# RWKV-7 stage: the order of the closing sums of a head pair, and two buffers for the low-rank weights

## The chip, the cores and the metric

The kernel runs on one core of a Trainium2 chip. The metric is the device time of one execution in microseconds. Lower is better. The engines named below are TensorE (PE, with PEld its weight loads), VectorE (DVE), ScalarE (ACT), GpSimd (POOL) and SyncE (SP), which here only issues DMAs.

## What is computed

One layer of a hybrid model over 640 tokens (512 latent, 128 context), width 2048: a combined input projection, an RWKV-7 branch (16 heads of 64), an HGRN2 branch, a gated merge, an output projection and 16 routed experts. The change touches the RWKV-7 branch alone. Cut to its end, per head and token:

```python
# y: sum of the two directions' scans; kd of direction d; g2: low-rank gate weights
bonus = bonus + jnp.sum(heads(r) * heads(kd) * p['rw_r_k'], axis=-1, keepdims=True) * heads(v)
...
mean = jnp.mean(y, axis=-1, keepdims=True)
var = jnp.mean(jnp.square(y - mean), axis=-1, keepdims=True)
y = ((y - mean) * lax.rsqrt(var + RW_LN_EPS)).reshape(B, T, RW_DIM) * p['rw_ln_w'] + p['rw_ln_b']
g = jax.nn.sigmoid(gd) @ p['rw_g2']
out = (y + bonus.reshape(B, T, RW_DIM)) * g
```

Before the scan each direction also needs `tanh(wd) @ rw_w2` and `ad @ rw_a2`, the other two low-rank products.

## The kernel before

`stage_rwkv` (L396) works in 8 rounds, one for each pair of heads. Two heads of 64 channels fill the 128 partitions, and the 640 tokens lie along the free axis. Everything is float32. Each engine runs an instruction list that is written out by hand; engines meet only at semaphores, written `W(name, n)` for a wait.

**TensorE** (L502 to L664) has two kinds of work. The dependent work of the round is the low-rank sums, the Gram matrices, a matrix inverse by doubling (`inverse`), the scan over 10 chunks (`scan`) and the closing sums. Between these stand pieces of an independent projection, `fill(n)`: n matmuls of 128x128 by 320 columns out of the tiles of `w_in`. In the trace one such float32 matmul is two records. A tile is 32 matmuls (`TILE`). Each round consumes 7 tiles: four gates, and then r, k and v of the next round. `first_gate(r)` = 3 + 7r is the first tile of round r, and `fill` counts matmuls over the whole stage, so the place at which a tile ends is fixed by the counts in the fills. Of the 224 matmuls of a round, 12 stand between the low-rank sums, then 80, 42 and 52 in front of the closing sums, which makes 186; the tile `first_gate(r) + 5` ends at 192. In the last round the fills run out early, and nothing stands between the closing sums.

`sums(lhsT, rhs, b)` (L521) is two matmuls, four records, into PSUM banks b and b+1. After the scan (L652 to L664) the order is: `fill(10)`, the bonus sums (banks 4, 5), the mean's sums (6, 7), `fill(8)`, the gate sums (4, 5), the variance's sums (6, 7), and a last `fill` of the 20 that are left, which ends the tile `first_gate(r) + 6`.

**ScalarE** (L723 to L737) after the scan: `ysum` out of PSUM (L728, L729, semaphore `y_taken`), `take_raw` of tile `first_gate(r) + 5` (L675, after a wait for the tile's end), the square of the centred y (L733, waits for `y_centred`), the square root (L735, waits for `var_sums`), `take_raw` of tile `first_gate(r) + 6`. The queue is in program order.

**VectorE** (L852 to L875) after the scan: the bonus products t1 (L852, L853), the final states (L858), bonus times v (L862), y less its mean (L864), then the reciprocal and the rest up to `outr` (L867 to L875, semaphore `round_done`). Then it mixes the raw r, k, v of the next round with their neighbours.

**SyncE** (L449 to L468) issues the tile loads into 3 slots; tile n waits until tile n-3 has been used. The low-rank weights of a round, 5 DMAs into `lw` (L459, L460), are issued right behind a tile's load:

```python
for n in range(TILES):
    if n >= SLOTS:
        sp.wait_ge(sem("tile_done"), n - SLOTS + 1)
    ...
    if n >= 10 and (n - 10) % 7 == 2:
        lora_weights((n - 10) // 7 + 1)
```

So the weights of round 1 stand behind the load of tile 12, those of round 2 behind that of tile 19, and so on. At the head of its round TensorE waits for them (`W("lw_in", ...)`, L624), and for `round_done` and `ln_root` of the round before.

**GpSimd** stores gates, final states and `outr`, and loads the start states of the next round once `outr` has been issued.

Of the kernel before, what the change touches and what calls it, by code (L numbers as in the profile page):

```python
# [12 lines left out]
P = 128  # L13
# [3 lines left out]
T = NS + NP  # L17
# [320 lines left out]
def stage_lora(nc, I, S):  # L338

    with ExitStack() as ctx:  # L340
        sb = lambda name, shape, dt=F32: ctx.enter_context(nc.sbuf_tensor(name, shape, dt))
        sg = lambda name: ctx.enter_context(nc.semaphore(name))
        w = S["wlora"]
        raw = sb("rawlora", [P, 3, T])
        cl = sb("clora", [P, 3])
        ps = ctx.enter_context(nc.psum_tensor("psL", [P, 8, 512], F32))
        s_p, s_raw, s_v, s_mix, s_th, s_z, s_out = map(sg, (
            "lora_projected", "lora_raw", "lora_vec", "lora_mixed", "lora_tanh", "lora_zeroed", "lora_rows"))
        block = ctx.enter_context(nc.Block())
        lora = S["lora"]  # L350

        @block.gpsimd
        def _(pool):
            nc.gpsimd.memset(S["lw"][:, :, :, :], 0.0).then_inc(s_z, 1)
            pool.wait_ge(s_z, 1)

        @block.tensor
        def _(pe):
            pe.wait_ge(S["wlora_in"], 16)
            for i in range(3):  # L360
                for h in range(2):
                    for k in range(KT):
                        mm = nc.tensor.matmul(ps[:, 2 * i + h, 0:HALF], w[:, k, i * P:(i + 1) * P],
                                              S["hT"][:, k, h * HALF:(h + 1) * HALF], start=(k == 0), stop=(k == KT - 1))
                mm.then_inc(s_p, 1)

        @block.scalar
        def _(act):
            for i in range(3):
                act.wait_ge(s_p, i + 1)  # L370
                nc.scalar.activation(as_halves(raw[:, i, :]), half_view(ps, 2 * i), ACT.Copy).then_inc(s_raw, 1)
            act.wait_ge(s_mix, 1)
            nc.scalar.activation(lora[:, 0, :], lora[:, 0, :], ACT.Tanh).then_inc(s_th, 1)
            nc.scalar.activation(lora[:, 2, :], lora[:, 2, :], ACT.Tanh, scale=0.5).then_inc(s_th, 1)

        @block.vector
        def _(dve):
            steps = [0]

            def link(ins):  # L380
                steps[0] += 1
                ins.then_inc(s_v, 1)
                dve.wait_ge(s_v, steps[0])
            t1 = S["ptab"][:, 1, :]
            link(nc.vector.tensor_tensor(cl[:, :], t1[:, MUL0:MUL0 + 3], t1[:, MUL1:MUL1 + 3], ALU.add))
            link(nc.vector.tensor_scalar(cl[:, :], cl[:, :], -1.0, 1.0, ALU.mult, ALU.add))
            for i in range(3):
                dve.wait_ge(s_raw, i + 1)
                mix_neighbours(nc, link, lora[:, i, :], raw[:, i, :], cl[:, i:i + 1], t1[:, MUL0 + i:MUL0 + i + 1],
                               t1[:, MUL1 + i:MUL1 + i + 1])  # L390
            dve.sem_inc(s_mix, 1)
            dve.wait_ge(s_th, 2)
            link(nc.vector.tensor_scalar(lora[:, 2, :], lora[:, 2, :], 0.5, 0.5, ALU.mult, ALU.add))


def stage_rwkv(nc, I, O, S):  # L396


    with ExitStack() as ctx:
# [4 lines left out]
        def sem(name):  # L404
            if name not in sems:
                sems[name] = nc.alloc_semaphore("rw_" + name)
            return sems[name]
# [17 lines left out]
        s0, sout = sb("s0", [P, 2, L]), sb("sout", [P, 2, L])  # L425
        ps = ctx.enter_context(nc.psum_tensor("psR", [P, 8, 512], F32))
        block = ctx.enter_context(nc.Block())
        g2, lora, ci = S["lw"], S["lora"], C["ci"]
        blockones = C["bd"][:, 0].rearrange("p g l -> p (g l)")

        def cols(b, n, width, at=0):
# [17 lines left out]
        @block.sync  # L449
        def _(sp):  # L450
            win = I["w_in"][0].rearrange("(k p) n -> p k n", p=P)

            def lora_weights(r):
                if r:
                    sp.wait_ge(sem("gate_sums"), r)
                    sp.wait_ge(sem("lora_sums"), 2 * r)
                for j, name in enumerate(("rw_w2", "rw_a2")):
                    for d in both:
                        sp.dma_start(g2[L * d:L * d + L, j, d, :], I[name][0, d][:, r * P:(r + 1) * P]).then_inc(sem("lw_in"), 16)  # L459
                sp.dma_start(g2[:, 2, 0, :], I["rw_g2"][0][:, r * P:(r + 1) * P]).then_inc(sem("lw_in"), 16)  # L460
            lora_weights(0)
            for n in range(TILES):
                if n >= SLOTS:
                    sp.wait_ge(sem("tile_done"), n - SLOTS + 1)
                c = tile_source(n)
                sp.dma_start(w[:, n % SLOTS, :, :], win[:, :, c:c + P]).then_inc(sem(f"w_in{n % SLOTS}"), 16)
                if n >= 10 and (n - 10) % 7 == 2:
                    lora_weights((n - 10) // 7 + 1)  # L468
# [34 lines left out]
        def _(pe):  # L503
# [117 lines left out]

            fill(3 * TILE)
            for r in range(PAIRS):
                W("lw_in", 80 * (r + 1))  # L624
                if r:
                    W("round_done", r)
                    W("ln_root", r)
                for d in both:
                    if d:
                        W("lora_taken", 4 * r + 2)  # L630
                    sums(g2[:, 0, d, :], lora[:, 0, :], 4)
                    sums(g2[:, 1, d, :], lora[:, 1, :], 6).then_inc(sem("lora_sums"), 1)
                    fill(6)
                W("lora_taken", 4 * r + 4)
                W("kk_squares", r + 1)
                sums(blockones, t3[:, :], 4).then_inc(sem("kk_sums"), 1)
                W("mixed", 3 * r + 3)
                for c in range(NCH):
                    mm = heads(ps[:, 6 + c // 8, (c % 8) * L:(c % 8 + 1) * L], mix[:, 2, c * L:(c + 1) * L], ci)
                mm.then_inc(sem("v_turned"), 1)  # L640
                fill(80)
                W("v_taken", r + 1)
                W("kk_max", r + 1)
                for d in both:
                    for k in range(1, 5):
                        W("factors", 8 * r + 4 * d + k) if k == 4 else None
                    grams(r, d)
                fill(42)
                inverse(r)
                fill(52)  # L650
                scan(r)
                fill(10)  # L652
                W("final_taken", 2 * r + 2)
                W("bonus_products", r + 1)
                sums(blockones, t1[:, :], 4).then_inc(sem("bonus_sums"), 1)
                W("y_taken", 2 * r + 2)
                sums(blockones, ysum[:, :], 6).then_inc(sem("mean_sums"), 1)
                fill(8)
                W("bonus_ready", r + 1)
                sums(g2[:, 2, 0, :], lora[:, 2, :], 4).then_inc(sem("gate_sums"), 1)  # L660
                W("y_centred", r + 1)
                W("y_squares", r + 1)
                sums(blockones, t2[:, :], 6).then_inc(sem("var_sums"), 1)
                fill(first_gate(r + 1) * TILE - done[0])  # L664

        @block.scalar
# [73 lines left out]
        def _(dve):  # L740
# [4 lines left out]
            def link(ins):  # L745
                line[0] += 1
                ins.then_inc(sem("vector_line"), 1)
                W("vector_line", line[0])
# [4 lines left out]
            for r in range(PAIRS):  # L753
# [79 lines left out]
                for j in range(NCH):  # L833
# [13 lines left out]
                    if j != 9 and j != 7:  # L847
                        for d in both:
                            c = order[d][j + 1]
                            W(f"state_ready{d}", 11 * r + j + 2)  # L850
                            link(V.tensor_scalar(Ec[d][:, :], Sc[d][:, q, :], etot[d][:, c:c + 1], None, ALU.mult))
                link(V.tensor_tensor(t1[:, :], kds[:, :], rT, ALU.mult))  # L852
                did(V.tensor_scalar(t1[:, :], t1[:, :], pp[:, 8:9], None, ALU.mult), "bonus_products", r + 1)  # L853
                for d in both:
                    W("final_turned", 2 * r + d + 1)
                    if r:
# [1 line left out]
                    V.tensor_copy(sout[:, d, :], ps[:, 4 + d, 0:L]).then_inc(sem("final_ready"), 1)  # L858
                    W("final_ready", 2 * r + d + 1)
                    dve.sem_inc(sem("final_taken"), 1)  # L860
                W("bonus_sums", r + 1)
                V.tensor_tensor(as_halves(t3[:, :]), half_view(ps, 4), as_halves(vT), ALU.mult).then_inc(sem("bonus_ready"), 1)  # L862
                W("mean_sums", r + 1)
                did(V.scalar_tensor_tensor(out=as_halves(t4[:, :]), in0=half_view(ps, 6), scalar=-1.0 / L,  # L864
                                           in1=as_halves(ysum[:, :]), op0=ALU.mult, op1=ALU.add), "y_centred", r + 1)
                W("ln_root", r + 1)
                link(V.reciprocal(t5[:, :], t5[:, :]))  # L867
                link(V.tensor_tensor(t4[:, :], t4[:, :], t5[:, :], ALU.mult))
# [1050 lines left out]
def build_layer(nc, I, O, per=None):  # L1919
    per = per or PER  # L1920
    with ExitStack() as ctx:
# [8 lines left out]
             "outh": nc.dram_tensor("outh_scratch", (HG_HEADS, P, T), F32, kind="Internal").ap()}  # L1930
        with nc.sbuf_tensor("hT", [P, KT, T], F32) as hT:
            S["hT"] = hT
            with nc.sbuf_tensor("lora", [P, 3, T], F32) as lora, nc.sbuf_tensor("lw", [P, 3, 2, P], F32) as lw:
                S["lora"], S["lw"] = lora, lw
                with nc.sbuf_tensor("wlora", [P, KT, 3 * P], F32) as wlora, nc.semaphore("wlora_in") as wlora_in:
                    S["wlora"], S["wlora_in"] = wlora, wlora_in
# [68 lines left out]
```

## Time and profile before

| | us |
|---|---|
| median of three runs | 5251.34 (5251.3 to 5255.42) |
| the profiled execution, device time | 5253.37 |
| the profiled execution, span of the trace | 5251.6 |
| RWKV stage within it, first low-rank sums to the last `outr` | 246 to 1969 |

The trace was read from the span's start. Each engine's busy time is the sum of its records; matmul ends are modelled. The idle time that stands before an instruction is put down to the releaser that came last. Where a row names a line inside a helper (L515 is `fill`, L523 is `sums`, L529 is `heads`), the tiles beside it say which call it was: `psR<-ysum,bdmask` are the mean's sums, `psR<-t,bdmask` the bonus, variance or kk sums, and `psR<-lora,lw` the low-rank and gate sums.

### The profile page before, as it was taken

The page shows a single profiled execution, that of the slowest core. Times are in us where ns is not written, and L with a number is a line of the kernel's source. Part 1 is how long each engine was busy: PE and PEld are TensorE (multiplying, and loading weights), DVE is VectorE, ACT ScalarE, POOL GpSimd, SP SyncE. Part 2 cuts the span into 40 slices and gives each one's busy share as a digit, 9 for nine tenths or more (in the row PEclk, how much of TensorE's full clock was granted, in tenths as well). Part 3 has the DMA queues.
Part 4 walks back from the last instruction along what each step waited for, and adds up shares of the span by engine and source line. Part 5 has one row for each costly group of instructions (what it writes and reads, how often), then busy time and mean ns, then how long its engine had stood idle before and what let it go on. Part 6 is the DMA issues. An engine that isn't in the chain of part 4 may idle for free. (4 is left out here: it accounts for less than half of the span.)

```text
span 5251.6 us, 93101 instructions
## 1 busy us (share of the span) xinstructions
PE 4820.1 (92%) x42061; PEld 3112.0 (59%) x42061; DVE 1518.6 (29%) x3157; ACT 603.7 (11%) x1099; POOL 94.5 (2%) x206
## 2 busy tenths in 40 slices
PE   5899999999999988999999699999798999999997
PEld 2676877768677676777777455576533434334332
DVE  2134243342433431455444411002102102102114
ACT  1111112211112120000001000001000000000001
POOL 0000000000000001000000000000000000000000
PEclk7999999999999999999999699999799999999998
DMA  8111121111111103111110488421396594794882
GB/s 321 50 45 50 32 64 31 44 51 31 53 42 44 41 10 89 48 52 51 46 53 12 146 280 271 152 56 32 136 363 272 213 365 193 275 358 196 313 334 112
DMA packets 430640, 699.36 MB, mean 133 GB/s; under 512 B 15246, under 2 KB 286932, under 8 KB 411860
## 3 DMA queue, kind: packets, MB, share of 16 engines
q1 hardware_dynamic: 426068, 679.82, 36.7%
q0 software_dynamic: 4224, 14.16, 0.7%
q8 instruction: 308, 5.05, 0.4%
q14 instruction: 40, 0.33, 0.0%
HBM read 671.39 MB, written 22.54 MB: 132 GB/s over the span
## 5 line engine op out<-in xcount | busy, mean ns | idle before, releaser
L515 PE MATMUL psR<-hT,wrkv 128*128 128x320 f32 x3584 | 980.7, 434 | 16.1 <-DMA wrkv<-in_w_in 16.1
L515 PEld LDWEIGHTS psR<-hT,wrkv 128*128 128x128 f32 x3584 | 681.1, 191 | 299.9 <-DMA wrkv<-in_w_in 16.6
L1004 PE MATMUL psH<-hT,whg 128*128 128x320 f32 x2560 | 724.8, 439 | 26.0 <-DMA whg<-in_w_in 25.2
L1004 PEld LDWEIGHTS psH<-hT,whg 128*128 128x128 f32 x2560 | 484.3, 193 | 215.1 <-DMA whg<-in_w_in 25.7
L1643 PE MATMUL psE<-hT,xg 128*32 128x512 f32 x2560 | 322.2, 623 | 44.4 <-ACT hidTp L1747 37.3
L529 PE MATMUL psR<-X 64*64 64x64 f32 x8960 | 286.2, 219 | 8.5 <-ACT X L718 3.7
L1295 PE MATMUL psM<-branches,wmg 128*128 128x512 f32 x512 | 265.0, 599 | 25.3 <-DMA branches<-outr_scratch 23.9
L529 PEld LDWEIGHTS psR<-X 64*64 64x64 f32 x8960 | 272.1, 135 | 25.0 <-ACT X L718 9.5
L1396 PE MATMUL psO<-mergedT,wout 128*128 128x320 f32 x1024 | 280.3, 435 | 7.0 <-DMA wout<-in_w_out 7.0
L1396 PEld LDWEIGHTS psO<-mergedT,wout 128*128 128x128 f32 x1024 | 195.6, 191 | 88.6 <-DMA wout<-in_w_out 7.1
L1808 DVE SCALAR_TENSOR_TENSOR hid<-hid,psE 128x512 f32<-128x512 f32 x16 | 11.0, 688 | 739.5 <-ACT hid L1741 739.5
L825 DVE TENSOR_TENSOR X<-X,psR 128x256 f32<-128x256 f32 (+1 forms) x240 | 90.5, 377 | 383.0 <-PE psR L529 381.2
L1643 PEld LDWEIGHTS psE<-hT,xg 128*32 128x32 f32 x2560 | 82.6, 114 | 183.1 <-issue 136.0
L1643 PE MATMUL psE<-mergedT,xg 128*32 128x512 f32 x1536 | 182.1, 592 | 0.0
L1648 PE MATMUL psE<-hT,xg 128*16 128x256 f32 x2560 | 172.0, 388 | 0.0
L1033 PEld LDWEIGHTS psH<-qs,ks 128*128 128x128 f32 x1120 | 154.2, 208 | 28.1 <-DVE ks L1185 13.7
L1296 PEld LDWEIGHTS psM<-branches,wmg 128*128 128x128 f32 x512 | 97.6, 191 | 123.1 <-issue 123.1
L1033 PE MATMUL psH<-qs,ks 128*128 128x128 f32 x1120 | 159.0, 294 | 9.9 <-DVE ks L1185 9.9
L1674 PE MATMUL psE<-hT,hidT 128*32 128x512 f32 x1280 | 154.4, 598 | 13.1 <-DVE x1a L1828 4.6
L1632 PE MATMUL psE<-sel,rows_a 128*128 128x256 f32 x512 | 133.8, 407 | 31.1 <-DVE selp L1792 31.1
L1648 PEld LDWEIGHTS psE<-hT,xg 128*16 128x16 f32 x2560 | 75.2, 100 | 140.1 <-issue 108.8
L1699 PE MATMUL psE<-selT,mergedT 128*128 128x512 f32 x256 | 148.4, 662 | 6.7 <-ACT selpT L1759 6.7
(336 smaller groups left out, 4982.7 us busy)
## 6 DMA issues: line engine op xcount, KB each, us to landing
hT<-in_moe_w_gate SPq DMA_DIRECT2D x96, 1024.0 KB, 6.5
hT<-in_moe_w_down SPq DMA_DIRECT2D x80, 1024.0 KB, 7.4
hT<-in_ada_w SPq DMA_DIRECT2D x64, 1024.0 KB, 7.5
hT<-in_moe_w_up SPq DMA_DIRECT2D x64, 1024.0 KB, 6.7
mergedT<-in_moe_w_up SPq DMA_DIRECT2D x64, 1024.0 KB, 7.4
wrkv<-in_w_in SPq DMA_DIRECT2D x56, 1024.0 KB, 6.0
mergedT<-in_moe_w_down SPq DMA_DIRECT2D x48, 1024.0 KB, 7.3
whg<-in_w_in SPq DMA_DIRECT2D x40, 1024.0 KB, 5.9
```

The costliest lines, as they stand in the source:

```text
L515: mm = nc.tensor.matmul(ps[:, 2 * (n % 2) + h, 0:HALF], w[:, n % SLOTS, k, :], S["hT"][:, k, h * HALF:(h + 1) * HALF], start=(k == 0), sto ...
L529: mm = nc.tensor.matmul(out[q], lhsT[q], rhs[q], start=start, stop=stop, skip_group_check=part)
L1004: mm = nc.tensor.matmul(ps[:, 2 * (i % 2) + h, 0:HALF], w[:, i, k, :], S["hT"][:, k, h * HALF:(h + 1) * HALF], start=(k == 0), stop=(k == ...
L1033: mm = nc.tensor.matmul(tok(4 + 2 * (n % 2 == 0), c), ks[d][:, c * P:(c + 1) * P], qs[d][:, c * P:(c + 1) * P], start=True, stop=True)
L1295: nc.tensor.matmul(SAMPLE(j, g), lhsT, br[:, g, k, 0:NS], start=(k == 0), stop=(k == PAIRS - 1))
L1296: mm = nc.tensor.matmul(PROMPT(j, g), lhsT, br[:, g, k, NS:T], start=(k == 0), stop=(k == PAIRS - 1))
L1396: mm = nc.tensor.matmul(ps[:, 2 * (j % 2) + h, 0:HALF], w[j % 2][:, k, :], mT[:, k, h * HALF:(h + 1) * HALF], start=(k == 0), stop=(k == K ...
L1632: nc.tensor.matmul(o[:, :, 0:CAP_S], rows[:, t, j * P:(j + 1) * P], sel[:, t, :, :], start=(t == 0), stop=(t == 3))
L1643: mm = nc.tensor.matmul(ps[MS * c + 32 * t:MS * c + 32 * t + 32, g, :], xg[:, kt, e, 32 * t:32 * t + 32], w[:, kk * FF + c * 512:kk * FF + ...
L1648: mm = nc.tensor.matmul(ps[32 * c:32 * c + MP, 2 + g, 0:256], xg[:, kt, e, MS:M], w[:, kk * FF + c * 256:kk * FF + (c + 1) * 256], start=( ...
L1674: mm = nc.tensor.matmul(ps[at:at + 32, 4 + c // 2, :], hidT[:, m % 4, m // 4, 32 * t:32 * t + 32], w[:, c * 512:(c + 1) * 512], start=(m = ...
L1699: nc.tensor.matmul(ps[:, b, :], ys[:, j * P:(j + 1) * P], selT[:, :], start=True, stop=True)
```

## The change

The change does three things.

- On TensorE the order behind the scan becomes: `fill(2)`, mean's sums, `fill(4)`, variance's sums, bonus sums, `fill(4)`, gate sums, and the `fill` of what is left, now 28 instead of 20. VectorE's order follows: final states, y less its mean, bonus products, bonus times v, reciprocal and the rest. ScalarE's list is as before.
- `lw` gets a second buffer, used by the parity of the round, with a semaphore for each buffer.
- The waits in front of the weights' DMAs look one round further back. The place of these DMAs in SyncE's list is as before.

```diff
-            nc.gpsimd.memset(S["lw"][:, :, :, :], 0.0).then_inc(s_z, 1)
+            nc.gpsimd.memset(S["lw"][:, :, :, :, :], 0.0).then_inc(s_z, 1)
...
-        g2, lora, ci = S["lw"], S["lora"], C["ci"]
+        g2, lora, ci = [S["lw"][:, i] for i in range(2)], S["lora"], C["ci"]
...
             def lora_weights(r):
-                if r:
-                    sp.wait_ge(sem("gate_sums"), r)
-                    sp.wait_ge(sem("lora_sums"), 2 * r)
+                if r >= 2:
+                    sp.wait_ge(sem("gate_sums"), r - 1)
+                    sp.wait_ge(sem("lora_sums"), 2 * r - 2)
...
-                W("lw_in", 80 * (r + 1))
+                W(f"lw_in{r % 2}", 80 * (r // 2 + 1))
...
                 scan(r)
-                fill(10)
+                fill(2)
+                W("y_taken", 2 * r + 2)
+                sums(blockones, ysum[:, :], 6).then_inc(sem("mean_sums"), 1)
+                fill(4)
+                W("y_centred", r + 1)
+                W("y_squares", r + 1)
+                sums(blockones, t2[:, :], 6).then_inc(sem("var_sums"), 1)
                 W("final_taken", 2 * r + 2)
                 W("bonus_products", r + 1)
                 sums(blockones, t1[:, :], 4).then_inc(sem("bonus_sums"), 1)
-                W("y_taken", 2 * r + 2)
-                sums(blockones, ysum[:, :], 6).then_inc(sem("mean_sums"), 1)
-                fill(8)
+                fill(4)
                 W("bonus_ready", r + 1)
-                sums(g2[:, 2, 0, :], lora[:, 2, :], 4).then_inc(sem("gate_sums"), 1)
-                W("y_centred", r + 1)
-                W("y_squares", r + 1)
-                sums(blockones, t2[:, :], 6).then_inc(sem("var_sums"), 1)
+                sums(g2[r % 2][:, 2, 0, :], lora[:, 2, :], 4).then_inc(sem("gate_sums"), 1)
                 fill(first_gate(r + 1) * TILE - done[0])
...
-                link(V.tensor_tensor(t1[:, :], kds[:, :], rT, ALU.mult))
-                did(V.tensor_scalar(t1[:, :], t1[:, :], pp[:, 8:9], None, ALU.mult), "bonus_products", r + 1)
                 for d in both:
                     W("final_turned", 2 * r + d + 1)
...
-                W("bonus_sums", r + 1)
-                V.tensor_tensor(as_halves(t3[:, :]), half_view(ps, 4), as_halves(vT), ALU.mult).then_inc(sem("bonus_ready"), 1)
                 W("mean_sums", r + 1)
                 did(V.scalar_tensor_tensor(out=as_halves(t4[:, :]), in0=half_view(ps, 6), scalar=-1.0 / L,
                                            in1=as_halves(ysum[:, :]), op0=ALU.mult, op1=ALU.add), "y_centred", r + 1)
+                link(V.tensor_tensor(t1[:, :], kds[:, :], rT, ALU.mult))
+                did(V.tensor_scalar(t1[:, :], t1[:, :], pp[:, 8:9], None, ALU.mult), "bonus_products", r + 1)
+                W("bonus_sums", r + 1)
+                V.tensor_tensor(as_halves(t3[:, :]), half_view(ps, 4), as_halves(vT), ALU.mult).then_inc(sem("bonus_ready"), 1)
                 W("ln_root", r + 1)
...
-            with nc.sbuf_tensor("lora", [P, 3, T], F32) as lora, nc.sbuf_tensor("lw", [P, 3, 2, P], F32) as lw:
+            with nc.sbuf_tensor("lora", [P, 3, T], F32) as lora, nc.sbuf_tensor("lw", [P, 2, 3, 2, P], F32) as lw:
```

## Rows read from the trace of the kernel before

**Rows 1.** The page: the span, and busy time, share and instructions of each engine

```profile
span 5251.6 us, 93101 instructions
PE 4820.1 (92%) x42061; PEld 3112.0 (59%) x42061; DVE 1518.6 (29%) x3157; ACT 603.7 (11%) x1099; POOL 94.5 (2%) x206
```

**Rows 2.** TensorE's waits, 450 to 2000 us: total, times, longest

```profile
PE psR L523 <- DMA lw<-in_rw_g: 50.6, 7, 7.4
```

**Rows 3.** Timeline, end of round 0: start, length, engine, work, count [idle before <-releaser]

```profile
432.79 5.65 PE L515 MATMUL psR<-hT,wrkv 128*128 128x320 f32 x20
432.80 0.27 ACT L729 ACTIVATE ysum<-psR 128x128 f32<-128x128 f32 x1
...
436.32 0.70 ACT L675 ACTIVATE raw<-psR 128x640 f32<-128x640 f32 x1 [3.25 <-PE psR L515]
...
446.89 10.93 PE L515 MATMUL psR<-hT,wrkv 128*128 128x320 f32 x40
...
447.99 4.15 DVE L867 RECIPROCAL t<-t 128x640 f32<-128x640 f32 x1 [6.54 <-ACT t L735]
...
454.55 0.82 DVE L875 TENSOR_TENSOR outr<-t,psR 128x640 f32<-128x640 f32 x1
...
457.86 0.70 ACT L675 ACTIVATE raw<-psR 128x640 f32<-128x640 f32 x1 [9.97 <-PE psR L515]
...
465.22 4.16 PE L523 MATMUL psR<-lora,lw 128*128 128x320 f32 x8 [7.40 <-DMA lw<-in_rw_g]
...
474.80 1.48 ACT L691 ACTIVATE lorasum<-psR,dp 128x640 f32<-128x640 f32 x2 [2.56 <-PE psR L523]
476.17 0.73 ACT L694 ACTIVATE t<-kk 128x640 f32<-128x640 f32 x1
...
479.18 0.82 DVE L767 TENSOR_SCALAR t<-psR 128x640 f32<-128x640 f32 x1 [12.94 <-PE psR L523]
```

**Rows 4.** Timeline of SyncE's DMA queue, the same boundary

```profile
457.85 0.37 SPq L466 DMA_DIRECT2D wrkv<-in_w_in  x1
458.33 2.64 SPq L459 DMA_DIRECT2D lw<-in_rw_w  x2
...
462.30 0.59 SPq L460 DMA_DIRECT2D lw<-in_rw_g  x1
```

**Rows 5.** Timeline, 457.6 to 457.9 us: the last record of a tile

```profile
457.39 0.43 PE L515 MATMUL psR<-hT,wrkv 128*128 128x320 f32 x1
```

**Rows 6.** Timeline, end of round 7, where no fills are left

```profile
1953.39 0.27 ACT L729 ACTIVATE ysum<-psR 128x128 f32<-128x128 f32 x1
...
1957.65 0.82 DVE L864 SCALAR_TENSOR_TENSOR t<-psR,ysum 128x640 f32<-128x640 f32 x1 [0.25 <-PE psR L523]
1958.51 0.74 ACT L733 ACTIVATE t<-t 128x640 f32<-128x640 f32 x1 [4.85 <-DVE t L864]
1959.27 1.28 ACT L735 ACT_TABLE_LOAD   x1
...
1959.39 1.31 PE L523 MATMUL psR<-t,bdmask 128*128 128x320 f32 x4 [0.59 <-ACT t L733]
...
1961.64 4.15 DVE L867 RECIPROCAL t<-t 128x640 f32<-128x640 f32 x1 [3.16 <-ACT t L735]
```

**Rows 7.** SyncE's timeline at the stage's start; no tile load is ahead here

```profile
182.56 1.20 SPq L459 DMA_DIRECT2D lw<-in_rw_w  x2
```

**Rows 8.** Stretches: length, busy us of PE, PEld, DVE, ACT, POOL, then PEclk, DMA share, GB/s

```profile
465.20:469.20 4.00, 3.98 (x8) 2.66 (x9) 0.90 (x2) 0.00 (x0) 0.00 (x0) 0.55 0.00 0
...
1953.40:1955.20 1.80, 0.06 (x3) 0.01 (x1) 1.40 (x4) 0.26 (x2) 0.00 (x0) 1.00 0.00 0
...
2190.20:2192.00 1.80, 1.79 (x7) 1.60 (x8) 1.65 (x2) 0.42 (x1) 0.00 (x0) 0.50 1.17 317
```

**Rows 9.** Timeline, TensorE behind two longer gaps: round 2's first sums; the HGRN2 stage

```profile
686.05 4.63 PE L523 MATMUL psR<-lora,lw 128*128 128x320 f32 x8 [7.11 <-DMA lw<-in_rw_g]
...
2190.21 1.33 PE L1018 MATMUL psH<-ident,halfraw 128*128 128x128 f32 x5 [3.27 <-DVE outh L1218]
```

More of the change, by code:

```diff
@@ L453, in lora_weights @@
             def lora_weights(r):
-                if r:
-                    sp.wait_ge(sem("gate_sums"), r)
-                    sp.wait_ge(sem("lora_sums"), 2 * r)
+                if r >= 2:
+                    sp.wait_ge(sem("gate_sums"), r - 1)
+                    sp.wait_ge(sem("lora_sums"), 2 * r - 2)
                 for j, name in enumerate(("rw_w2", "rw_a2")):
                     for d in both:
-                        sp.dma_start(g2[L * d:L * d + L, j, d, :], I[name][0, d][:, r * P:(r + 1) * P]).then_inc(sem("lw_in"), 16)
-                sp.dma_start(g2[:, 2, 0, :], I["rw_g2"][0][:, r * P:(r + 1) * P]).then_inc(sem("lw_in"), 16)
+                        sp.dma_start(g2[r % 2][L * d:L * d + L, j, d, :], I[name][0, d][:, r * P:(r + 1) * P]).then_inc(sem(f"lw_in{r % 2}"), 16)
+                sp.dma_start(g2[r % 2][:, 2, 0, :], I["rw_g2"][0][:, r * P:(r + 1) * P]).then_inc(sem(f"lw_in{r % 2}"), 16)
             lora_weights(0)
@@ L630, in _ @@
                         W("lora_taken", 4 * r + 2)
-                    sums(g2[:, 0, d, :], lora[:, 0, :], 4)
-                    sums(g2[:, 1, d, :], lora[:, 1, :], 6).then_inc(sem("lora_sums"), 1)
+                    sums(g2[r % 2][:, 0, d, :], lora[:, 0, :], 4)
+                    sums(g2[r % 2][:, 1, d, :], lora[:, 1, :], 6).then_inc(sem("lora_sums"), 1)
                     fill(6)
```

## The prediction

> **What bounds the kernel now.** I read the page first: TensorE is busy for 4820 of 5252 us [rows 1], so what lengthens its list lengthens the kernel, and other engines matter where it waits for them. Next the table of its waits over the RWKV stage [rows 2]. The reader should see that one wait is large: 7 times, once at each boundary between rounds, the low-rank sums wait for the last of the weights' DMAs, 50.6 us in all. No wait for `round_done`, `ln_root` or a closing sum is of that size. The timeline of a boundary [rows 3] shows why. VectorE ends the tail of round 0 at 454.55 + 0.82 = 455.4, while TensorE is in its last 20 matmuls until 457.8. So the tail, which the change shortens, ends 2.4 us before anyone needs it. SyncE's queue [rows 4] then issues tile 12's load at 457.85, with the end of tile 9, and behind it the five weight DMAs, the last at 462.30. TensorE goes on at 465.22.
>
> **Two buffers.** SyncE reaches `lora_weights(1)` only behind the load of tile 12, and that load waits until 10 tiles have been used, which is the last matmul of round 0. The diff leaves this place alone. The waits that it relaxes (gate and low-rank sums of the round that is ending) were met long before that matmul. So the DMAs go out at the tile's end as before, and the 7.4 us stay: worth 0. The larger memset is once on GpSimd under the low-rank projection, 0; the extra semaphore 0.
>
> The Trainium skill, "DMA: Bandwidth & Descriptors", section "Rules for kernel authors", advises issuing a DMA early and waiting late so that its fixed cost lies under compute. A second buffer is what would allow that here, but the list doesn't use it; what it would give is a rival below.
>
> **The new order, rounds 0 to 6.** Matmul work is the same: 10 + 8 + 20 matmuls of fill become 2 + 4 + 4 + 28. Only waits can differ. The spacing of full-rate records is (10.93 - 0.43) / 39 = 0.269 us [rows 3, 5]. In the times of round 0:
> - `fill(2)` starts at 432.79 and is 4 records, so the mean's sums could start at 433.87. They need `ysum`, ready at 432.80 + 0.27 = 433.07 [rows 3]: no wait.
> - The mean's last record starts 7 spacings after 432.79, at 434.67. From a last record's start to a waiting engine's start is 457.86 - 457.39 = 0.47 [rows 3, 5]. VectorE centres y from 435.14 for 0.82 [rows 6], until 435.96.
> - `fill(4)` brings the count to 186 + 2 + 4 = 192, exactly the end of tile `first_gate(r) + 5`. Its last record starts at 432.79 + 15 x 0.269 = 436.83; TensorE could go on at 437.10. It goes to the variance's sums, which need the square of the centred y.
> - ScalarE's list has `take_raw` of that very tile **in front of** the square. So y is ready at 435.96 and the square doesn't start. `take_raw` starts at 436.83 + 0.47 = 437.30 and takes 0.70; the square starts 0.11 before its end, as L694 does behind L691 with its wait already met (474.80 + 1.48 - 476.17) [rows 3]. It runs 437.89 to 438.63, and TensorE restarts 0.14 later, as at 1958.51 + 0.74 to 1959.39 [rows 6], at 438.77. That is 1.67 us late. The first four records after an idle take 1.31 instead of 3 x 0.269 + 0.43 = 1.24 [rows 3, 5, 6]: 0.07 more. **Loss 1.74 us.**
> - Bounds: 1.85 without that overlap, 1.60 if the restart costs nothing and weight loads run ahead. I take 1.74, since the overlap has a row.
>
> In the old order this wait was covered by `fill(8)` and the gate sums between mean and variance, and the tile's end fell into `fill(10)`, four matmuls ahead. Nothing covers it now, and behind the waiting variance sums everything of TensorE is queued: bonus, gate, 28 matmuls of fill, the tile's end, and by it SyncE's load and weights.
>
> Later waits: the bonus products are two VectorE operations behind the centring, ready by about 437.7, before TensorE gets to the bonus sums. Bonus times v starts 0.47 after the last bonus record, takes 0.82, and its signal takes about 0.14 to reach TensorE, together 1.4 us; `fill(4)` gives 0.27 + 8 x 0.269 = 2.4. No wait. The root follows the variance's sums at about 440.1; the reciprocal starts when bonus times v is done, at about 442.0, instead of 447.99. So `round_done` comes near 449.4 instead of 455.4, with 10 us of slack instead of 2.4. Nobody takes this up: TensorE stands at the weights until 465.22 + 1.74. VectorE's head start of 6 us ends in its mixing of v, which needs the last tile, and then at L767, before which it already idles for 12.94 us waiting for TensorE [rows 3].
>
> 7 boundaries x 1.74 = **+12.2 us**.
>
> **The last round** has no fills and ScalarE takes no tile, so the chain is what counts. Now the mean's sums start 0.14 after `ysum` (1953.39 + 0.27), at 1953.80, and end at 1955.11; y is centred 1955.14 to 1955.96; square to 1956.74; variance's sums from 1956.88, bonus behind them until 1956.88 + 1.31 + 4 x 0.269 = 1959.27; bonus times v until about 1960.12; reciprocal at 1960.16. In the trace it starts at 1961.64 [rows 6]: **-1.5 us**. The square root ends at about 1959.0, before the reciprocal wants it.
>
> One term here is disputed. Between square and root ScalarE loads a table; the trace has the load at 1959.27 for 1.28, and the root starts as soon as the variance's sums are in [rows 6]. The Trainium skill, "ScalarE: Activation LUTs", section "What ACT_TABLE_LOAD costs", puts a switch at about 2.66 us, drain included. By it the root would start at 1959.4 and end at 1960.2, and the gain would be an estimated 1.3 instead of 1.5. The measured row decides.
>
> **Sum.** +12.2 - 1.5 = +10.7 us. Against the profiled execution: 5253.4 to 5264.1. That execution lies 2.0 above the median of the runs; from the median 5251.34 it is **5262.0 us**, 0.20% slower. About 0.2% (10.5 us) is what a measurement of this kernel can tell from no change, so the forecast sits on that line.
>
> **Rivals.**
> 1. *The weights land sooner (not slower).* The store of `outr` and the loads of the start states follow `round_done`, today some 2 us ahead of the weights' DMAs, then about 8. If they are why the first two issues take 2.64 us, where without a tile ahead they take 1.20 [rows 4, 7], the wait shrinks by 1.44 x 7 = 10.1, and the time is 5251.9. It decides if the wait at the weights falls to 6.0 or less. Against it: a tile load of 1 MB stands 0.5 us ahead in the same queue, before and after, and explains the 2.64 as well. 8%.
> 2. *The lost time is given back in the next round*, because VectorE is 6 us early; then only -1.5 is left, 5249.8. It needs a later wait of TensorE for VectorE; L767's idle speaks against it. 5%.
> 3. *The second buffer hides the loads*, by the place in the list I misread: -50.6 [rows 2], and the slow matmuls behind each wait go too (8 records in 4.16 us where 7 x 0.269 + 0.43 = 2.31 is full rate [rows 3, 5]), 7 x 1.85 = 12.9; 5262.0 - 63.5 = 5198.5. 2%.
> 4. *The clock falls in the new gap.* Behind the 7.4 us gap the granted clock is 0.55, near 1.2 GHz, and behind one of 3.27 us it is 0.50; in a gap of 1.8 us in the last round it stays at 1.00, 2.4 GHz [rows 8, 9]. The new gap of 1.7 us is like the last. If it falls, each costs up to 1.85 more: +12.9, 5274.9. 10%.
>
> **Numbers.** The forecast has 75%. Its own range: the loss at 1.60 to 1.85 gives +9.7 to +11.5. The slow spell behind the weights differs between boundaries, 4.16 against 4.63 us [rows 3, 9], and all boundaries move: 7 x 0.47 = 3.3 either way. So 5257.7 to 5266.1. The wider range reaches down to rival 1, and goes up by half the 4 us that lie between the runs: 5251 to 5268, with rivals 2, 3 and 4 outside. Slower by over 0.2%: 41% of the forecast's part and rival 4, 51%. Within 0.2%: the forecast's 34%, rivals 1 and 2, 47%. Faster: rival 3, 2%.
>
> **What the changed profile would show.** The variance's sums with an idle of 1.6 us before them in seven rounds, released by the square at L733, which starts right behind L675. The weights' wait still at 7 x 7.0 to 7.4, with SyncE's L459 0.5 us behind the tile load. `outr` some 10 us before the last tile's end. In the last round the reciprocal 6.5 us after `ysum` is ready, where it is 8.0 now [rows 6]. Clock 1.00 through the closing sums. I am wrong if the square starts before `take_raw`, if the weights' wait changes by more than 0.5, or if the clock drops there.

## The result

The changed kernel takes 5259.67 us (median of 20 runs, 5256.95 to 5266.26). Before takes 5251.32 us in the same comparison (20 runs, 5247.14 to 5255.9). The ratio is 1.0017, with a 95% interval of 1.0010 to 1.0024: slower, by about 8 us. The forecast was 5262.0 us. It gave 51% to slower by over 0.2% and 47% to within 0.2%; the measured 0.17% lies in the second, on the less favoured side of that line, though 20 runs of each tell it clearly from no change.

The page of the changed kernel, first the span and the busy times, as in [rows 1]:

```profile
span 5255.3 us, 93099 instructions
PE 4817.3 (92%) x42061; PEld 3108.7 (59%) x42061; DVE 1519.5 (29%) x3157; ACT 602.4 (11%) x1099; POOL 95.1 (2%) x206
```

TensorE's waits in the RWKV stage, 450 to 2000 us, as in [rows 2] (total, times, longest):

```profile
PE psR L523 <- DMA lw<-in_rw_g: 51.0, 7, 7.5
...
PE psR L523 <- ACT t L734: 10.8, 7, 1.8
```

The wait at the weights is what it was, 51.0 us against 50.6. Under it stands a wait for L734, which is the square: seven times in this window, 10.8 us. Six of these are the waits of rounds 1 to 6, 1.51 us each, and the seventh, 1.78 us, is the last round's; round 0's, also 1.51 us, lies ahead of the window. Before has one such wait, 0.59 us in the last round [rows 6]. (In the changed kernel these lines of ScalarE and VectorE have numbers one higher: L734 is L733 of before, L676 is L675, L868 is L867. The centring, L864 of before, is L861.)

The timeline of the end of round 0, to be laid beside [rows 3]:

```profile
430.71 1.34 PE L515 MATMUL psR<-hT,wrkv 128*128 128x320 f32 x4
430.71 0.27 ACT L730 ACTIVATE ysum<-psR 128x128 f32<-128x128 f32 x1
...
431.89 1.24 PE L523 MATMUL psR<-ysum,bdmask 128*128 128x320 f32 x4
...
432.96 2.32 PE L515 MATMUL psR<-hT,wrkv 128*128 128x320 f32 x8
433.16 0.82 DVE L861 SCALAR_TENSOR_TENSOR t<-psR,ysum 128x640 f32<-128x640 f32 x1 [1.98 <-PE psR L523]
...
435.32 0.70 ACT L676 ACTIVATE raw<-psR 128x640 f32<-128x640 f32 x1 [4.33 <-PE psR L515]
435.92 0.73 ACT L734 ACTIVATE t<-t 128x640 f32<-128x640 f32 x1
...
436.79 2.39 PE L523 MATMUL psR<-t,bdmask 128*128 128x320 f32 x8 [1.51 <-ACT t L734]
...
440.04 4.14 DVE L868 RECIPROCAL t<-t 128x640 f32<-128x640 f32 x1
...
446.58 0.82 DVE L876 TENSOR_TENSOR outr<-t,psR 128x640 f32<-128x640 f32 x1
...
457.52 0.70 ACT L676 ACTIVATE raw<-psR 128x640 f32<-128x640 f32 x1 [18.59 <-PE psR L515]
...
464.76 4.64 PE L523 MATMUL psR<-lora,lw 128*128 128x320 f32 x8 [7.27 <-DMA lw<-in_rw_g]
```

The reader should see three things. The centred y is there at 433.16 + 0.82 = 433.98, and the square (L734) starts only at 435.92, behind the take of the tile (L676) that TensorE has just ended. TensorE stands idle for 1.51 us before the variance's and bonus sums. (The idle is counted from the modelled end of the last record, 0.43 us after its start. Without the wait the next record would start 0.27 us after it, so the sums are 0.16 us later than the idle says.) And the tail now ends at 446.58 + 0.82 = 447.4, 10 us before the last tile's end, where nobody is waiting for it, since TensorE then stands at the weights for 7.27 us as before.

SyncE's queue at this boundary, as in [rows 4]:

```profile
457.51 0.37 SPq L466 DMA_DIRECT2D wrkv<-in_w_in  x1
457.92 2.41 SPq L459 DMA_DIRECT2D lw<-in_rw_w  x2
...
461.66 0.59 SPq L460 DMA_DIRECT2D lw<-in_rw_g  x1
```

To see where the time lies, I cut each trace at four places: the first low-rank sums (start of the RWKV stage), the start of the last `outr`, the first matmul of the HGRN2 stage, and the first of the merge. In us, with the mean length of a round between the low-rank sums of round 1 and those of round 7:

| trace | RWKV stage | one round | HGRN2 stage |
|---|---|---|---|
| before | 1722.35 | 221.61 | 995.61 |
| after | 1733.82 | 223.43 | 990.69 |

The RWKV stage is 11.5 us longer. The HGRN2 stage, where no instruction was changed, is 4.9 shorter. The rest of the two traces differs too: what stands before the RWKV stage took 245.85 us in one and 243.77 in the other, and over all traces of this document it took 243.7 to 248.8, whatever the kernel. So a whole time of one run says little of a change of this size.

### The profile page after: what moved, and what is told of

Its sections match the earlier page's. It is cut to its first block and busy times, and to the rows that moved or that the text cites. A ratio compares the mean times of both kernels' runs of the same rounds, so it can differ in the third digit from the quotient of the medians.

```text
span 5255.3 us, 93099 instructions
## 1 busy us (share of the span) xinstructions
PE 4817.3 (92%) x42061; PEld 3108.7 (59%) x42061; DVE 1519.5 (29%) x3157; ACT 602.4 (11%) x1099; POOL 95.1 (2%) x206
```

## The experiments

All are edits of the kernel before or of the changed kernel. Times are medians (11 runs in experiments 1 to 4, 4 runs in 5 to 7), ratios are to before in the same comparison, with 95% intervals.

**1. The two buffers alone.** The second and third point of the change, put into the kernel before; order of the sums as before.

> The two buffers for the low-rank weights alone, with the old order of the closing sums. Theory (the weights' DMAs keep their place behind a tile load, so the second buffer changes nothing): within 2 us of before, seven waits at the weights of 7.0 to 7.5 us as before. Rival (the second buffer shortens the wait, or its placement in memory costs something, and part of the measured +8 us is its own): more than 4 us off before, either way.

Measured: 5253.18 us, before 5253.45, ratio 1.0002 (0.9993 to 1.0011). RWKV stage 1722.4 us, that of before. Its wait at the weights:

```profile
PE psR L523 <- DMA lw<-in_rw_g: 50.6, 7, 7.5
```

The second buffer alone neither helps nor costs anything that shows.

**2. The new order alone.** The changed kernel with the one buffer of before.

> The new order alone, with one buffer for the weights. Theory: all of the change is here, so the time is that of the changed kernel, +8 us (+6 to +12), and seven waits of 1.5 to 1.8 us stand before the variance's sums. Rival (the second buffer carries part of it): the time lies nearer to before.

Measured: 5261.04 us, ratio 1.0018 (1.0009 to 1.0027); RWKV stage 1732.9 us, 10.6 more than before, and again the same waits for the square, 10.8 us in the window from 450 to 2000 us. It is 0.9 less than with the whole change: in this trace the last round's sums are slow, which costs 1.5 (see experiment 3), and the matmuls behind the weights' wait are quicker, on average 7.6 us to the second low-rank sums against 7.9. All of the loss lies in the order.

**3. The square first.** The changed kernel, with ScalarE's list turned round in one place:

```diff
-                if not last:
-                    take_raw(first_gate(r) + 5, 1, r + 1)
                 W("y_centred", r + 1)
                 A(t2[:, :], t4[:, :], ACT.Square).then_inc(sem("y_squares"), 1)
+                if not last:
+                    take_raw(first_gate(r) + 5, 1, r + 1)
```

> The changed kernel with one step moved on ScalarE: the square of the centred y stands in front of the take of tile first_gate(r)+5. Theory (ScalarE's order makes TensorE wait): the seven waits before the variance's sums go, at 1.74 us each, so 12 us less than the changed kernel and 1 to 2 us less than before, which is what the last round gains; about 5248. Rival (the wait is one for VectorE's centred y, or its time comes back as another wait behind it): the wait stays above 1 us, or goes and the time stays within 3 us of the changed kernel.

Measured: 5250.54 us, ratio 0.9996 (0.9987 to 1.0005). The end of round 0 in its timeline:

```profile
437.89 0.82 DVE L861 SCALAR_TENSOR_TENSOR t<-psR,ysum 128x640 f32<-128x640 f32 x1 [1.98 <-PE psR L523]
438.75 0.74 ACT L732 ACTIVATE t<-t 128x640 f32<-128x640 f32 x1 [3.04 <-DVE t L861]
...
439.84 2.32 PE L523 MATMUL psR<-t,bdmask 128*128 128x320 f32 x8
...
440.04 0.70 ACT L676 ACTIVATE raw<-psR 128x640 f32<-128x640 f32 x1 [0.56 <-PE psR L515]
```

The square now starts 0.04 us after the centring ends, the sums follow the fill without an idle, and a round takes 221.62 us, as before the change. So ScalarE's order was the cause, and nothing comes back behind it. The 1.5 us that the last round should gain against before isn't there, though: the stage is 1722.8 us. Its last round shows why:

```profile
1959.88 3.99 PE L523 MATMUL psR<-t,bdmask 128*128 128x320 f32 x8 [1.78 <-ACT t L732]
```

Eight records took 3.99 us here and 2.39 in the changed kernel: 1.6 us, which is the gain. Behind the gap of 1.78 us the granted clock is 0.51 here. More on this below.

**4. Six matmuls instead of four** between the mean's and the variance's sums.

```diff
-                fill(4)
+                fill(6)
                 W("y_centred", r + 1)
```

> The changed kernel with fill(6) instead of fill(4) between the mean's and the variance's sums; the last fill of the round is 2 matmuls shorter. Theory: the tile still ends at its fourth matmul, ScalarE needs the same time from there, and two more matmuls (4 records of 0.269, 1.08 us) cover it; of each wait 0.6 to 0.7 us stays, so 7.5 us less than the changed kernel, about +1 against before. Rival (the wait has a fixed part, or the centred y sets it): the wait stays whole, time as the changed kernel.

Measured: 5250.6 us, ratio 0.9998 (0.9989 to 1.0007). The idle before the variance's sums is 0.43 us instead of 1.51, 1.08 less, just the two matmuls. But a round takes 221.69 us, only 0.08 more than before, where I expected some 0.65 more. So the wait shrank as expected and the time did not. Experiment 12 takes this up.

**5. The weights earlier.** The changed kernel, with the DMAs of the low-rank weights one tile earlier in SyncE's list:

```diff
-                if n >= 10 and (n - 10) % 7 == 2:
+                if n >= 10 and (n - 10) % 7 == 1:
```

> The changed kernel, with the weights' DMAs behind the load of tile first_gate(r+1)+1 instead of +2, so that they go out at the end of tile first_gate(r)+5, about 20 us before the round's end. Theory (their place in SyncE's list sets the 7.3 us wait, not the number of buffers): the seven waits of 7.3 us go (51.0 us), and with them the half-rate matmuls behind (4.64 instead of 2.32 us, 7 times, 16 us); 65 us less than the changed kernel, about 5194. Rival (the wait covers another one, for the end of VectorE's mixing or for ScalarE): a new wait of several us in front of the kk sums or the second low-rank sums, and a gain under 40 us.

Measured: 5191.3 us, ratio 0.9882 (0.9866 to 0.9899). The wait at the weights is gone and the sums run at full rate; the first boundary:

```profile
454.60 6.62 PE L515 MATMUL psR<-hT,wrkv 128*128 128x320 f32 x24
461.06 2.32 PE L523 MATMUL psR<-lora,lw 128*128 128x320 f32 x8
```

A round takes 213.56 us, 9.87 less than with the change alone: the wait of 7.3 and the slow matmuls behind it, 7.9 - 5.4 = 2.5 up to the second low-rank sums. It was the place in the list.

**6. The kernel before with the same edit,** one buffer and old order.

> The kernel before (old order, one buffer), with the weights' DMAs behind the load of tile first_gate(r+1)+1. With one buffer they wait for the gate sums of the round, which end 12 us before the round's last matmul, while the five DMAs take 7. Theory: one buffer is enough, the wait goes as well, 50.6 + 7 x 2.3 = 67 us less than before, about 5185. Rival (the early issue needs the second buffer): waits of several us at the weights stay.

Measured: 5183.39 us, ratio 0.9869 (0.9853 to 0.9886), a round of 211.82 us, and no wait at the weights. The gate sums hold the DMAs back until 444.38, which is still early enough:

```profile
434.69 0.37 SPq L466 DMA_DIRECT2D wrkv<-in_w_in  x1
444.38 1.11 SPq L459 DMA_DIRECT2D lw<-in_rw_w  x2
445.54 1.24 SPq L459 DMA_DIRECT2D lw<-in_rw_a  x2
446.81 0.59 SPq L460 DMA_DIRECT2D lw<-in_rw_g  x1
```

One buffer is enough. These rows also bear on rival 1 of the prediction. Where the tile load is nearly 10 us ahead, the first two issues take 1.11 us; where it is 0.4 us ahead, they take 2.41, although in the changed kernel GpSimd's DMAs, which follow `outr`, had moved 8 us further ahead. In experiment 5, where the DMAs that follow `outr` are issued only at 451.4, 12 us behind the weights, the first two issues still take 2.60, 0.4 us behind a tile load. So the longer time goes with the tile load directly ahead, and not with GpSimd's DMAs.

**7. Both repairs,** the edits of experiments 3 and 5 together.

> Changed kernel with both repairs: weights' DMAs one tile earlier, and the square in front of the tile's take on ScalarE. Theory: the two gains add, 65 + 12 = 77 us less than the changed kernel, about 5182, a little below the old order with early weights, by the 1.5 us of the last round. Rival (behind the vanished wait another engine is late, which the order of the closing sums then matters for): the square's place gives clearly more or less than 12 us here.

Measured: 5180.11 us, ratio 0.9863 (0.9847 to 0.9880), the lowest median; a round of 211.83 us. It lies 11.2 us below experiment 5. In the traces the RWKV stage is 13.8 below: seven rounds of 1.73 are 12.1, and the last round's sums are slow in experiment 5 and not here, 1.7. The stage of this trace, 1652.0 us, lies 1.4 us below that of experiment 6, which is the gain of the last round. The whole times of 6 and 7 are too close for their intervals to tell apart.

Experiments 5 and 7 give the cleanest measure of the disputed wait, since no slow spell stands in their rounds: 213.56 - 211.83 = **1.73 us** a round.

**8 to 11. Second traces** of the changed kernel, of before, and of the kernels of 3 and 7, one run each.

> The changed kernel once more, for a second trace of the stages. In the first trace the RWKV stage is 11.4 us longer than before, but the HGRN2 stage, which the change doesn't touch, is 5.0 us shorter (990.6 against 995.6). Theory (the HGRN2 stage has two lengths by where its gaps fall against the clock, a matter of the single run): the RWKV stage again +9 to +13, the HGRN2 stage either 990 to 991 or 994 to 996. Rival (the shorter HGRN2 stage belongs to the changed kernel): 990.6 within 0.5 again; alone this run doesn't tell, but with the traces of the other kernels it does.

> The kernel before once more, for a second trace of its stages. So far the three traces with the old order have a HGRN2 stage of 994.1 to 995.6 us, and six of the seven with the new order have 990.1 to 991.1; the seventh (square first) has 993.9. Theory (by chance of the single run): about an even chance of 990 to 991 here. Rival (it belongs to the kernel, by when its RWKV stage ends): 994 to 996 again.

> The changed kernel with the square in front of the tile's take, once more. Its RWKV stage was 1722.8 us, 11.0 shorter than the changed kernel's, with 13 us expected. Theory (by chance of the single run): HGRN2 stage of either length, and the RWKV stage 1720 to 1723. Rival (the length belongs to the kernel): 993.9 within 0.5 again.

> The kernel with both repairs once more. Theory (by chance of the single run): HGRN2 stage of either length, RWKV stage 1652 within 1. Rival (the length belongs to the kernel): 990.4 within 0.5 again.

Measured, with the other traces beside them (us):

| kernel | RWKV stage | HGRN2 stage |
|---|---|---|
| before, two traces | 1722.4, 1722.3 | 995.6, 995.4 |
| 1: buffers alone; 6: old order, early weights | 1722.4; 1653.4 | 994.1; 994.5 |
| changed kernel, two traces | 1733.8, 1733.9 | 990.7, 990.1 |
| 2: order alone; 4: fill(6); 5: early weights | 1732.9; 1722.7; 1665.9 | 990.9; 990.5; 991.1 |
| 3: square first, two traces | 1722.8, 1722.6 | 993.9, 991.4 |
| 7: both repairs, two traces | 1652.0, 1652.2 | 990.4, 992.1 |

The RWKV stage repeats within 0.2 us in each pair, so its 11.5 us are firm. Of what was expected of the HGRN2 stage, the even chance of a short stage in experiment 9 did not come (995.4), and in experiments 10 and 11 the rival failed (991.4 and 992.1, where it wanted 993.9 and 990.4 again); experiment 8 fits both. The HGRN2 stage moves by up to 2.5 us in one kernel (3 and 7), so it doesn't belong to the kernel alone. But chance alone doesn't fit either: all four traces of the old order are at 994 or above, all ten of the new order (with that of experiment 12, 991.2) below it, and both traces of each of the two kernels compared lie on their own side. What decides is open.

**12. Six matmuls, with early weights,** the edits of 4 and 5 together, one run.

> fill(6) before the variance's sums, with early weights, so that no half-rate spell blurs the rounds. From first low-rank sums to first low-rank sums a round takes 213.56 us with early weights and fill(4), and 211.83 with early weights and the square first, where TensorE doesn't wait. Theory (two more matmuls cover 1.08 us of the wait of 1.73; in the earlier run with fill(6) and late weights the 0.65 that stays was hidden by shorter half-rate spells behind the weights): 212.4 to 212.6 us. Rival (fill(6) covers the whole wait's cost, which is what the earlier rounds of 221.69 against 221.61 say when taken at their word): 211.8 to 211.95 us.

Measured: 212.47 us a round. That is the theory's value: 0.64 more than with the square first, 1.09 less than with `fill(4)`. So in experiment 4 a remaining loss of 0.64 a round was there and something paid it back. In its trace the eight low-rank records behind the weights' wait take 3.88 to 4.41 us, where before has 4.16 once and 4.62 to 4.64 in the others [rows 3, 9], and from these records to the second low-rank sums pass 7.25 us on average against 7.77. The half-rate spell behind the wait was shorter, by 0.5 us a round. 0.64 less 0.52 leaves 0.12, beside the 0.08 measured there. Why the spell is shorter with `fill(6)`, no run shows.

## Why the prediction held

- **Bound, and the tail off the path: right.** [rows 2, 3] say that TensorE waits for the weights and for nothing else of size. The tail came to end 10 us before the last tile's end instead of 2.4, as worked out, and gained nothing.
- **Two buffers, 0: right.** Experiment 1 has the stage time of before to the tenth. The reason was right too: the place in SyncE's list, as experiments 5 and 6 show.
- **The wait before the variance's sums, 1.74 us in seven rounds: right in place, cause and size.** The take of the tile stands 0.60 us ahead of the square, the overlap of 0.1 that I took from [rows 3]. From where the variance's sums could have started, 0.27 after the start of the last fill record, they are 1.67 late, as forecast; the idle shown, 1.51, is less by the 0.16 named above, and under the forecast's sign of 1.6. The clean measure is 1.73. Between the traces of before and after a round grew by 1.82 (1.82 and 1.84 with the second traces), which includes a longer spell behind the weights, 7.9 against 7.8 us on average up to the second low-rank sums.
- **The last round, -1.5: right.** From `ysum` ready to the reciprocal it is 1971.04 - 1964.63 = 6.4 us, where 6.5 was forecast and 8.0 was before [rows 6]. The lines of the changed kernel's last round:

```profile
1964.36 0.27 ACT L730 ACTIVATE ysum<-psR 128x128 f32<-128x128 f32 x1
...
1966.92 0.74 ACT L734 ACTIVATE t<-t 128x640 f32<-128x640 f32 x1 [2.29 <-DVE t L861]
...
1967.67 1.28 ACT L736 ACT_TABLE_LOAD   x1
...
1967.80 2.39 PE L523 MATMUL psR<-t,bdmask 128*128 128x320 f32 x8 [1.78 <-ACT t L734]
1969.15 0.79 ACT L736 ACTIVATE t<-psR,epsv 128x640 f32<-128x640 f32 x1 [0.20 <-PE psR L523]
...
1971.04 4.14 DVE L868 RECIPROCAL t<-t 128x640 f32<-128x640 f32 x1
```

- **The table load.** The square ends at 1966.92 + 0.74 = 1967.66, the load starts right behind it, and the root starts at 1969.15, 1.49 after the square, with the variance's sums as the last thing it waited for. A switch of 2.66 us, as the Trainium skill ("ScalarE: Activation LUTs", "What ACT_TABLE_LOAD costs") has it, would have held it until 1970.3. Here the load costs its own 1.28.
- **The sum for the stage, +10.7: measured +11.5 and +11.6.** The longer spell behind the weights, some 0.15 us in each of seven rounds, is about what the sum lacks; the range had 3.3 for such differences. The whole came out lower, +8.35. The HGRN2 stage, on which the prediction has nothing, took back 4.9 and 5.3 in the two pairs of traces, which would leave some +6.4; the other 2 us are not located, and the runs of one kernel lie up to 9 us apart. That the median lies near the forecast is therefore in part luck: the prediction left out a term of 5 us, which is small beside its range.
- **Rivals.** 1 and 2 didn't happen: the wait at the weights stayed at 7.3, and nothing in the next round took up the loss. 3 was priced at 63.5 for hiding the loads, and experiment 5, which hides them, has a stage 68.0 us below the changed kernel's, although its last round loses 1.7 by the clock; the term that was too small is the slow spell, put at 1.85 from the first eight records alone, while up to the second low-rank sums it costs about 7.8 - 5.4 = 2.4 a round in before and 2.5 in the changed kernel. But it isn't the second buffer that brings it. 4, the clock in the new gap: it stayed at 1.00 in all seven gaps of rounds 0 to 6. Stretches of round 0 in the changed kernel (length, busy us of PE, PEld, DVE, ACT, POOL, then PEclk, DMA share, GB/s), as in [rows 8]:

```profile
435.00:436.70 1.70, 0.28 (x2) 0.00 (x0) 0.44 (x1) 1.36 (x3) 0.00 (x0) 1.00 0.10 27
436.80:439.00 2.20, 2.20 (x8) 1.59 (x9) 0.00 (x0) 1.94 (x2) 0.00 (x0) 1.00 1.02 298
```

But the rival named the right behaviour, and it does strike in a place that I hadn't looked at: the last round, below.

## What to carry to other kernels

A wait is covered by what stands between in **every** queue that its signal passes through. When a sum is moved up on one engine, write down the end of each piece of fill work and look who takes it: here the fill's count ended a tile exactly where the sums wanted the square, and the in-order ScalarE took the tile first.

A second buffer moved nothing by itself here. If a load stands in its queue behind something that is released late, it is the place that has to move, and then one buffer may do.

Before shortening a tail, find who waits for its end. If something later is still waited for, the tail has slack, and shortening it gains nothing: here only the last round, which nothing later held up, had 1.5 us to give.

## What the runs showed of the hardware

**A gap of 1.8 us can cost the clock, or not.** In the last round of the new order TensorE waits 1.78 us for the square. In four traces (the changed kernel twice, experiment 7 twice) the eight records behind it took 2.39 us. In six others (experiments 2, 3 twice, 4, 5, 12) they took 3.88 to 4.08. The stretch behind the gap in experiment 3:

```profile
1959.88:1963.20 3.32, 3.32 (x7) 2.18 (x8) 0.53 (x1) 1.95 (x2) 0.00 (x0) 0.51 0.02 5
```

The granted clock is 0.51 there, near 1.2 GHz, where the changed kernel has 1.00 behind the same gap. So my reading of [rows 8], one gap of 1.8 us in the old last round that kept 1.00, was too narrow a base. In all four traces of the old order the last round kept the full rate. So did all 28 gaps of 1.51 us in rounds 0 to 6 (the changed kernel twice, experiments 2 and 5), which have the dense records of a fill in front of them, while in the last round the gap stands behind the scan's small matmuls and the four records of the mean's sums. Experiments 3 and 10 had the same kernel and both fell, experiments 7 and 11 both didn't; what decides is open. Where the clock fell, the last round's gain of 1.5 us was gone.

**The same gap of 3.27 us in the HGRN2 stage costs 2.8 us or nothing.** The first such gap in before, and in the changed kernel:

```profile
2190.21 1.33 PE L1018 MATMUL psH<-ident,halfraw 128*128 128x128 f32 x5 [3.27 <-DVE outh L1218]
2191.33 11.05 PE L1004 MATMUL psH<-hT,whg 128*128 128x320 f32 x32
```

```profile
2199.11 0.76 PE L1019 MATMUL psH<-ident,halfraw 128*128 128x128 f32 x5 [3.27 <-DVE outh L1219]
2199.71 8.78 PE L1005 MATMUL psH<-hT,whg 128*128 128x320 f32 x32
```

From the end of the gap to the end of these records it is 12.17 us in one (granted clock 0.50 at the start [rows 8]) and 9.38 in the other (1.00 throughout). Behind this first gap the four traces of the old order and the first of experiment 3 take the longer time (37 records in 11.9 to 12.2 us), the other nine the shorter (9.2). The same five have the long HGRN2 stages, 993.9 to 995.6 us, where the nine have 990.1 to 992.1. So this one place makes up 2.8 of the 4.9 us between before and after; the rest is spread over the stage. Whether an edit upstream decides on which side it falls is open. Either way some us can come or go in a stage that the edit doesn't touch, and only stage times, not the whole, show the change's own size.
